# An eight-phase depthwise convolution with staged transfers in the second layer of a two-layer decoder trunk on eight cores

## The chip, the cores and the metric

The kernel runs on the 8 cores of one Trainium2 chip. Each core takes one prompt sequence of 2048 tokens and 16 of the 128 single-token sample rows; nothing is exchanged between the cores. The metric is the time on the device of the slowest core, in microseconds (us), as a median over runs.

## What is computed

The reference, cut to its two layers (the model width is 1024; the prompt batch is 8 x 2048 tokens):

```python
def even_layer(h, ...):                      # layer 0
    q, k, v, g, a_low, hb, gate_b, gate_c, z_b = _split(h @ w_in, EVEN_SPLITS)
    ...                                      # gated linear attention, 4 heads, chunks
    y, new_buf = causal_dwconv(gate_c * hb, buf, w_sconv)      # width 3
    y = gate_b * y * jax.nn.silu(z_b)
    out = jnp.concatenate([o, y], axis=-1) @ w_out

def odd_layer(h, buf, ...):                  # layer 1
    a, a_gate, z = jnp.split(h @ w_in + b_in, 3, axis=-1)
    u = a * jax.nn.sigmoid(a_gate)
    y, new_buf = causal_dwconv(u, buf, w_dw)                   # width 31
    y = jax.nn.silu(layernorm(y + b_dw, ln_g, ln_b)) * jax.nn.silu(z)
    return y @ w_out + b_out, new_buf
```

Before each layer stands an RMSNorm, after each a residual sum, and at the end a last RMSNorm. The layer norm of layer 1 is taken over the 1024 channels of a token. Outputs are the rows `y` and `ys`, and the new states of both layers.

## The kernel before

Five hand-written instruction streams (PE, ACT, DVE, POOL and SP) meet at semaphores; each engine runs its list in the order in which the functions issue it, so this order sets everything. Three parts follow each other.

**Part 1** (`p1_steps`, `pe_piece`) is the short convolution of layer 0. **Part 2** (`pe_P2` and its sisters) walks through 16 chunks of 128 tokens, with attention, the output projection of layer 0, and the transposed normed input `hT` of layer 1. Both stay as they are, but for the places named below.

**Part 3** is layer 1 (`pe_C`, `act_C`, `dve_C`, `pool_C`, `sp_C`), in two halves.

*The steps.* For each of 8 groups of 128 channels, `pe_cproj(c, b)` makes the two projections for 5 pieces of 416 (the last 400) tokens, 16 matmuls a piece. ACT takes the sigmoid of one (line 1249), and DVE multiplies (`dve_u`, line 1590) into `uc`. The depthwise convolution runs on PE: `uc` is written with 4 phases of the token number apart, goes out to DRAM (`ud`, SP line 454) and comes back as `X` (line 459) with 4 phases x 32 channels on the 128 partitions. A group of 32 channels then needs 9 matmuls of 128x128 on 512 columns (`pe_conv`, line 912), 4 groups in a step. Their weights `Wcv` are built by POOL from the taps `wtap` (line 574), 7 buffers. ACT adds the bias into `ystage` (line 1259) and squares into `yst` (1262), DVE casts into `yst` (1597), and PE sums value and square over the channels with the matrix `phase` (`pe_stat`, line 924). `ystage` goes out to `yd` (SP line 463). In step c PE does the 5 pieces of c and then the four convolutions of group c-1.

*The tail.* From the sums come mean and variance of a token (`var`, `rsl`, `nmr`); `pe_bc` (line 950) spreads them over the partitions with the matrix `row`. For each of 4 blocks of 512 tokens `pe_z` (936) makes the gate, ACT its silu (`szc`, 1218); `yd` comes back as `ybl` (SP line 511); `dve_ln` (1637, 1641) norms; ACT takes the silu (`sl`, 1226); POOL multiplies (`ycT`, 586); `pe_cout` (955, 957) projects, with the bias as a matmul on one row; `dve_add` (1660) adds the residual row in `xo`; ACT sums squares (`act_fin`, 1234); `dve_fin` (1665) scales; SP writes `y` (491). The sample tokens' small path (`czs`, `sts`, `couts`) runs inside this order.

Of the kernel before, what the change touches and what calls it, by code (L numbers as in the profile page):

```python
# [15 lines left out]
NS = 16  # L16
# [12 lines left out]
    ("bdwg", [128, 32], F32), ("wtap", [128, 32, 36], F32), ("scct", [128, 8, 16, 30], F32),  # L29
    ("lng", [128, 8], F32), ("lnb", [128, 8], F32), ("binc", [128, 24], F32),  # L30
    ("bout", [1, 1024], F32), ("fgbc", [128, 1024], F32), ("quad", [128, 2, 256], F32),
    ("c_identb", [128, 128], BF16), ("c_identf", [128, 128], F32), ("c_trib", [128, 128], BF16),
    ("c_eye32", [128, 32], F32), ("c_phase", [128, 128], BF16), ("c_row", [128, 4, 128], F32),
# [7 lines left out]
          ("bdw", [128, 8]), ("bdwg", [128, 32]), ("lng", [128, 8]), ("lnb", [128, 8]), ("binc", [128, 24])]  # L41
# [15 lines left out]
def build_nc():  # L57
# [9 lines left out]
    ud = nc.dram_tensor("ud", [8, 128, 4, 512], BF16, kind="Internal").ap()  # L67
    yd = nc.dram_tensor("yd", [128, 8, 4, 512], F32, kind="Internal").ap()
# [28 lines left out]
    xo = [rr[:, i * 1024:(i + 1) * 1024] for i in range(8)]  # L97
# [109 lines left out]
    uc = [sb("uc%d" % i, [128, 4, 512], BF16, esC1) for i in range(2)]
    sg = [sb("sg%d" % i, [128, 416], F32, esC1) for i in range(2)]
    esC1.close()
    esC2 = ExitStack()  # L210
    szc = [sb("szc%d" % i, [128, 512], F32, esC2) for i in range(8)]
    ycT = [sb("ycT%d" % i, [128, 8, 512], BF16, esC2) for i in range(2)]
    dd = [sb("dd%d" % i, [128, 512], F32, esC2) for i in range(2)]
    t2 = [sb("t2%d" % i, [128, 512], F32, esC2) for i in range(2)]
    sl = [sb("sl%d" % i, [128, 512], F32, esC2) for i in range(2)]
    ybl = [sb("ybl%d" % i, [128, 4, 512], F32, esC2) for i in range(3)]
    junk = sb("junk", [128, 1024], BF16, esC2)
    usTc = ycT[1][:16, 0:4, :].rearrange("p c n -> p (c n)").bitcast(F32)
    ccpb = ycT[1][:30, 4:8, :].rearrange("p c n -> p (c n)").bitcast(F32)
    esC2.close()  # L220
# [1639 lines left out]
```

## Time and profile before

| | |
|---|---|
| median of 3 runs | 1152.98 us (1152.52 to 1153.55) |
| the profiled execution | 1157.2 us, span of its slowest core 1155.4 us |
| spans of the 8 cores | 1147.3 to 1155.4 us, granted clock 0.937 to 0.941 |
| PE / DVE / ACT / POOL busy in the span | 958.5 / 546.0 / 472.1 / 178.8 us |
| HBM read and written | 107.27 MB, 40.57 MB |

The profile follows the slowest core. All times in it are counted from the start of its span, which is 1.8 us shorter than the execution's own time. Busy PE is the time in which a matmul was under way; two matmuls overlap, so the spacing of their starts, not their own length, says what one costs.

### The profile page before, as it was taken

The numbers are of one execution on the slowest core, as the hardware profiler recorded it, in microseconds if no ns is written. First come the engines' busy times: TensorE is split into PE (matmuls) and PEld (weight loads), VectorE is DVE, ScalarE is ACT, GpSimd is POOL, SyncE is SP. The second block draws the span as 40 slices with busy tenths as digits, with TensorE's granted clock in tenths as the row PEclk, the third lists the DMA queues.
The fourth block names the chain that finished last, engine by engine and source line by source line (L and its number), as shares of the span: only waits on it lengthen the run. The fifth ranks groups of instructions, "written<-read, shape, count | busy, mean of one in ns | idle before, by whom it ended". The sixth has DMA issues, their size and how long they took to land.

```text
span 1155.4 us, 17533 instructions; the slowest of 8 cores (1147.3 to 1155.4 us)
## 1 busy us (share of the span) xinstructions
PE 958.5 (83%) x5627; PEld 485.9 (42%) x5627; DVE 546.0 (47%) x969; ACT 472.1 (41%) x946; POOL 178.8 (15%) x170
## 2 busy tenths in 40 slices
PE   0368799999989999999999998707999998297976
PEld 0244455555544444444444444403444444043422
DVE  0364656555546545554344444306444431451575
ACT  2244422222246555665455644102333344345362
POOL 1000000000022122220000011402234300330340
PEclk9978899999979999999999999958999999698987
DMA  9432098770024334331111129972233335711436
GB/s 171 112 89 76 17 158 132 110 110 1 1 89 130 127 128 133 124 126 67 38 56 38 55 60 169 197 210 55 73 92 92 84 100 143 222 46 35 126 132 218
DMA packets 52453, 119.54 MB, mean 103 GB/s; under 512 B 6399, under 2 KB 28175, under 8 KB 50285
## 3 DMA queue, kind: packets, MB, share of 16 engines
q1 hardware_dynamic: 42333, 74.11, 22.2%
q0 software_dynamic: 10032, 44.31, 19.9%
q8 instruction: 48, 0.79, 0.3%
q14 instruction: 40, 0.33, 0.1%
HBM read 107.27 MB, written 40.57 MB: 128 GB/s over the span
## 4 chain that ended last, share of the span: by engine, by line
PE 66%; ACT 11%; DMA 8%; DVE 7%; issue 5%; SPq 3%; ACTq 0%; DVEq 0%; POOL 0%; POOLq 0%
PE ps L612 20%; PE ps L671 11%; PE ps L899 7%; PE ps L747 5%; PE ps L739 5%; PE ps L957 4%; PE ps L936 4%; PE ps L912 4%; DMA ud<-sb_uc 3%; SPq L410 2%; DVE sb_yst L1597 2%; DMA sb_ybl<-yd 2%; DMA sb_xr<-x 1%; DMA glap<-sb_rr 1%; ACT sb_om L1095 1%
## 5 line engine op out<-in xcount | busy, mean ns | idle before, releaser
L612 PE MATMUL ps<-sb_hT,sb_Wsc 128*128 128x416 bf16 (+1 forms) x1280 | 233.1, 346 | 1.6 <-DVE sb_hT L1318 1.6
L671 PE MATMUL ps<-sb_rr,sb_hT 128*128 128x512 bf16 x768 | 175.4, 383 | 0.0
L612 PEld LDWEIGHTS ps<-sb_hT,sb_Wsc 128*128 128x128 bf16 x1280 | 127.8, 100 | 105.4 <-issue 11.9
L899 PE MATMUL ps<-sb_hT,sb_rr 128*128 128x416 bf16 (+1 forms) x640 | 114.8, 341 | 6.4 <-DVE sb_uc L1590 6.4
L671 PEld LDWEIGHTS ps<-sb_rr,sb_hT 128*128 128x128 bf16 x768 | 74.8, 99 | 85.3 <-issue 5.6
L912 PE MATMUL ps<-sb_X,sb_Wcv 128*128 128x512 bf16 x288 | 69.0, 386 | 32.3 <-DMA sb_X<-ud 32.3
L574 POOL TENSOR_TENSOR sb_Wcv<-sb_eye,sb_wtap 128x1152 bf16<-128x1152 f32 x32 | 67.9, 2132 | 154.0 <-PE ps L912 133.3
L899 PEld LDWEIGHTS ps<-sb_hT,sb_rr 128*128 128x128 bf16 x640 | 63.0, 99 | 57.2 <-issue 8.8
L936 PE MATMUL ps<-sb_hT,sb_rr 128*128 128x512 bf16 x256 | 61.8, 402 | 25.3 <-DVE sb_szs L1705 15.4
L1597 DVE CAST sb_yst<-sb_ystage 128x512 bf16<-128x512 f32 x32 | 43.2, 1351 | 75.7 <-ACT sb_ystage L1259 74.8
L597 PE MATMUL ps<-sb_identb,sb_xn 128*128 128x128 bf16 (+1 forms) x136 | 16.1, 293 | 65.2 <-DVE sb_xn L1313 41.0
L1138 ACT ACTIVATE sb_xn<-sb_xt 128x1024 bf16<-128x1024 f32 x16 | 16.9, 1057 | 125.8 <-PE ps L772 100.7
L586 POOL TENSOR_TENSOR sb_ycT<-sb_sl,sb_szc 128x512 bf16<-128x512 f32 x32 | 44.6, 1397 | 139.1 <-ACT sb_sl L1226 118.6
L957 PE MATMUL ps<-sb_rr,sb_ycT 128*128 128x512 bf16 x256 | 65.8, 403 | 0.0
L1590 DVE SCALAR_TENSOR_TENSOR sb_uc<-ps,sb_c_binc,sb_sg 128x416 bf16<-128x416 f32 (+1 forms) x40 | 37.5, 942 | 57.0 <-ACT sb_sg L1249 57.0
L1249 ACT ACTIVATE sb_sg<-ps,sb_c_binc 128x416 f32<-128x416 f32 (+1 forms) x40 | 24.2, 604 | 94.5 <-PE ps L899 94.5
L739 PE MATMUL ps<-sb_Wob,sb_yT 128*128 128x512 bf16 x256 | 61.4, 383 | 0.0
L747 PE MATMUL ps<-sb_rr,sb_omTf 128*128 128x512 bf16 x256 | 58.7, 383 | 0.0
L912 PEld LDWEIGHTS ps<-sb_X,sb_Wcv 128*128 128x128 bf16 x288 | 28.5, 99 | 67.3 <-issue 35.2
L1039 ACT COPY sb_rr<-ps 128x416 f32<-128x416 f32 (+1 forms) x40 | 20.1, 503 | 85.0 <-PE ps L612 85.0
L1343 DVE SCALAR_TENSOR_TENSOR sb_tb<-sb_ub,sb_c_wsT,sb_tb 128x416 f32<-128x416 f32 (+1 forms) x40 | 25.8, 645 | 61.0 <-ACT sb_tb L1043 61.0
L1259 ACT ACTIVATE sb_ystage<-ps,sb_c_bdwg 128x512 f32<-128x512 f32 x32 | 22.0, 687 | 75.6 <-PE ps L912 75.6
(241 smaller groups left out, 1325.7 us busy)
## 6 DMA issues: line engine op xcount, KB each, us to landing
sb_xr<-x SPq DMA_DIRECT2D x16, 512.0 KB, 4.7
sb_Wsc<-w_sc POOLq DMA_DIRECT2D x8, 1024.0 KB, 12.4
sb_xt<-x SPq DMA_DIRECT2D x16, 512.0 KB, 4.4
sb_s0r<-sgla POOLq DMA_DIRECT2D x32, 256.0 KB, 3.3
glas<-sb_s0r POOLq DMA_DIRECT2D x32, 256.0 KB, 3.1
x1d<-sb_xt SPq DMA_DIRECT2D x16, 512.0 KB, 2.8
yd<-sb_ystage SPq DMA_DIRECT2D x32, 256.0 KB, 4.3
sb_rr<-x1d SPq DMA_DIRECT2D x16, 512.0 KB, 8.7
```

What stands on the lines that cost most here:

```text
L574: pool.tensor_tensor(out=Wcv[g % 7][:].rearrange("k m (p c) -> k (m p) c", p=4), in0=eye32[:].rearrange("k (o c) -> k o c", o=1).broadcast ...
L586: pool.tensor_tensor(out=ycT[b % 2][:, c, :], in0=sl[k % 2][:], in1=szc[c][:], op=ALU.mult).then_inc(S("pool_ycT"), 1)
L612: mm = pe.matmul(bk(key)[:, :n], Wsc[c % 3][:, kc, g, :], hT[:, kc, 416 * b:416 * b + n], start=(kc == 0), stop=(kc == 7))
L671: mm = pe.matmul(bk((nm, t))[:nt(t), :], hT[:, kc, col0(t):col0(t) + nt(t)], WG[nm][:, kc, :], start=(kc == 0), stop=(kc == 7))
L739: pe.matmul(bk(key)[:], yT[:, c, col0(t):col0(t) + 128], Wob[:, c, n * 512:(n + 1) * 512], start=(c == 0), stop=False)
L747: mm = pe.matmul(bk(key)[:], omTf[:, kc * 128:(kc + 1) * 128], Wot[:, kc, n * 512:(n + 1) * 512], start=False, stop=(kc == 7))
L899: mm = pe.matmul(bk(key)[:, :n], Wab[c][:, kc, g, :], hT[:, kc, 416 * b:416 * b + n], start=(kc == 0), stop=(kc == 7))
L912: mm = pe.matmul(bk(key)[:], Wcv[g % 7][:, m, :], X[c % 2][:, g % 4, 8 - m:520 - m], start=(m == 0), stop=(m == 8))
L936: mm = pe.matmul(bk(key)[:], Wz[:, c, kc, :], hT[:, kc, 512 * b:512 * (b + 1)], start=(kc == 0), stop=(kc == 7))
L957: mm = pe.matmul(bk(key)[:ntok, :], lhs[:, c, :], Woc[:, c, n * 512:(n + 1) * 512], start=False, stop=(c == 7))
L1590: dve.scalar_tensor_tensor(out=uc[c % 2][:, :, 104 * b:104 * b + np_ // 4], in0=pa[:, :np_].rearrange("k (n p) -> k p n", p=4), scalar=bia ...
L1597: dve.tensor_copy(out=yst[g % 2][:, 0, :], in_=ystage[(g // 4) % 2][:, g % 4, :]).then_inc(S("dve_yst"), 1)
```

## The change

Part 3 is rewritten; in parts 1 and 2 only the copy of the old convolution state (`ccs`, 1.9 MB, DRAM to DRAM) comes new, moved from part 3 to the start of part 2 on SP, and one semaphore is shared.

- 8 phases x 16 channels on the partitions in place of 4 x 32. A group of 16 channels needs 5 matmuls on 256 columns; two groups fill a bank (`pe_conv(y)`, 32 pairs, 10 matmuls each). POOL builds 64 sets of weights, each 128x640 in place of 32 of 128x1152; 8 buffers.
- The pair's result is biased by DVE (`dve_y`) and read from SBUF twice by ACT (`act_y`: copy, square). `pe_stat(y)` is 4 matmuls with 32 columns of weights on 256 columns, at the four 32-row strips of one bank, a pair or two later than the convolution. Three banks take turns for the pairs in place of two.
- `X` comes in 8 transfers of 16 partitions, `ystage` goes out in 8 of 128 KB (4 of 256 KB before). `ybl` comes in 4 transfers per half block, into the memory of `ystage` (2 buffers in place of 3).
- Loads are staged: `row`, `quad`, `wdT`, `scct` no longer stand ahead of `ud` of step 0; `w_z` and `w_oc` are issued by POOL inside the list of weight builds. A residual row is loaded in each step, and POOL adds the output bias to the first 8, so half of the bias matmuls go.
- The sample taps are 8 pairs of DVE instructions (480 elements each) spread over steps 1 to 4, in place of one block of 9 after step 1.
- In the tail PE does 8 gate products, the small sums and transposes, the last four pairs, 6 more gate products, and only then the first spreading; the norm of block b+1 runs beside the output projection of block b.

Core of the diff:

```diff
-        sp.dma_start(out=wtap[:], in_=D["wtap"]).then_inc(S("wtap_in"), 16)
-        sp.dma_start(out=row[:], in_=D["c_row"]).then_inc(S("row_in"), 16)
-        sp.dma_start(out=quad[:], in_=D["quad"]).then_inc(S("quad_in"), 16)
-        sp.dma_start(out=wdT[:], in_=D["wdT"]).then_inc(S("wdT_in"), 16)
-        sp.dma_start(out=phase[:], in_=D["c_phase"]).then_inc(S("phase_in"), 16)
-        sp.dma_start(out=scct[:], in_=D["scct"]).then_inc(S("scct_in"), 16)
+        sp.dma_start(out=eye16, in_=D["c_eye16"]).then_inc(S("wtap_in"), 16)
+        sp.dma_start(out=wtap, in_=D["wtap"]).then_inc(S("wtap_in"), 16)
+        sp.dma_start(out=phase, in_=D["c_phase"]).then_inc(S("phase_in"), 16)
         sp.wait_ge(S("out_glap"), 16)
-        sp.dma_start(out=fgbc, in_=D["fgbc"]).then_inc(S("fg_in"), 16)
-        sp.dma_start(out=D["ccs"][:, 0:29, :], in_=D["scc"][:, 1:30, :]).then_inc(S("out_ccs"), 16)
+        sp.dma_start(out=bobc, in_=D["bobc"]).then_inc(S("bobc_in"), 16)
...
-                for r in range(4):
-                    sp.dma_start(out=X[c % 2][32 * r:32 * r + 32, :, 8:520], in_=ud[c].rearrange("(g q) r n -> q r g n", g=4)[:, r]).then_inc(S("x_cv%d" % (c % 2)), 16)
+                for r in range(8):
+                    sp.dma_start(out=X[c % 2][16 * r:16 * r + 16, :, 4:260], in_=ud[c].rearrange("(g q) r n -> q r g n", g=8)[:, r]).then_inc(S("x_cv%d" % (c % 2)), 16)
+                if c == 0:
+                    sp.dma_start(out=wdT, in_=D["wdT"]).then_inc(S("wdT_in"), 16)
+                    sp.dma_start(out=scct, in_=D["scct"]).then_inc(S("scct_in"), 16)
...
-        for m in range(9):
-            mm = pe.matmul(bk(key)[:], Wcv[g % 7][:, m, :], X[c % 2][:, g % 4, 8 - m:520 - m], start=(m == 0), stop=(m == 8))
+        for i in range(2):
+            g = 2 * y + i
+            pe.wait_ge(S("pool_wcv"), g + 1)
+            for m in range(5):
+                mm = pe.matmul(bk(key)[:, 256 * i:256 * (i + 1)], Wcv[g % 8][:, m, :], X[c % 2][:, g % 8, 4 - m:260 - m], start=(m == 0), stop=(m == 4))
...
+        for a in range(2):
+            for i in range(2):
+                k = 32 * (2 * a + i)
+                mm = pe.matmul(bk("st")[k:k + 32, 0:256], phase, yst[y % 2][:, a, 256 * i:256 * (i + 1)], start=(y == 0), stop=(y == 31))
...
+                pe_cproj(c, b)
+                if c > 0 and b == 4:
+                    for y in range(4 * c - 4, 4 * c):
+                        pe_conv(y)
+                        if y >= 2:
+                            pe_stat(y - 2)
...
+        pe_bc(1)
+        pe_cout_b(0)
+        pe_bc(2)
+        for k in range(20, 32):
+            pe_z(k)
+        pe_bc(3)
...
+        if L < 2:
+            for i in range(2):
+                sp.wait_ge(S("y_out%d" % i), 128 * 4)
+        else:
+            sp.wait_ge(S("dve_t2"), 4 * (L - 2) + 4)
+        for c in range(4):
+            sp.dma_start(out=ybl[L % 2][:, c, :].rearrange("k (p n) -> k p n", p=4),
+                         in_=yd[b % 2, 4 * h + c, :, :, 128 * (b // 2):128 * (b // 2 + 1)]).then_inc(S("yb_in%d" % (L % 2)), 16)
```

PE, one step of part 3 (its five pieces, then the four convolutions of the group before) in the kernel before; `sb_hT,sb_rr` is the projection, `sb_X,sb_Wcv` the convolution, `sb_yst,sb_phase` the sums:

```order
L899 MATMUL ps<-sb_hT,sb_rr 128x416 x64
L899 MATMUL ps<-sb_hT,sb_rr 128x400 x16
L912 MATMUL ps<-sb_X,sb_Wcv 128x512 x9
L924 MATMUL ps<-sb_yst,sb_phase 128x512 x2
L912 MATMUL ps<-sb_X,sb_Wcv 128x512 x9
L924 MATMUL ps<-sb_yst,sb_phase 128x512 x2
```

and in the changed one, where all buffers of part 3 are one tile `sb_cc`:

```order
L930 MATMUL ps<-sb_hT,sb_rr 128x416 x64
L930 MATMUL ps<-sb_hT,sb_rr 128x400 x16
L945 MATMUL ps<-sb_cc 128x256 x10
L957 MATMUL ps<-sb_cc 32x256 x4
L945 MATMUL ps<-sb_cc 128x256 x10
L957 MATMUL ps<-sb_cc 32x256 x4
```

The pieces stand as before; each convolution is 10 matmuls of half the width, each sum 4 matmuls of a quarter of the output rows.

PE, from the last convolution to the first output product, changed kernel (L977 gate product, L966 sums spread to all phases, L994 `pe_bc`, L1058 the sample gates, L1003 the output projection):

```order
L945 MATMUL ps<-sb_cc 128x256 x10
L957 MATMUL ps<-sb_cc 32x256 x4
L977 MATMUL ps<-sb_hT,sb_rr 128x512 x16
L957 MATMUL ps<-sb_cc 32x256 x8
L977 MATMUL ps<-sb_hT,sb_rr 128x512 x8
L966 MATMUL ps<-sb_cc 128x256 x2
L977 MATMUL ps<-sb_hT,sb_rr 128x512 x24
L994 MATMUL ps<-sb_cc 128x128 x8
L977 MATMUL ps<-sb_hT,sb_rr 128x512 x48
L1058 MATMUL ps<-sb_hT,sb_rr 128x16 x64
L994 MATMUL ps<-sb_cc 128x128 x8
L1003 MATMUL ps<-sb_rr,sb_cc 128x512 x64
```

The first spreading moved behind six gate products that follow the last convolution, and the second one ahead of the first output projection.

SP, the same place of the changed kernel (the last `ystage` out to `yd`, the first two half blocks back, then `row`, which `pe_bc` needs):

```order
L475 DMA yd<-sb_cc 16x8x256 x16
L531 DMA sb_cc<-yd 128x4x128 x8
L479 DMA sb_cc<-c_row 128x1024
L482 DMA ccs<-sb_cc 16x1024
L483 DMA ccp<-sb_cc 30x1024
L485 DMA sb_rr<-fgbc 128x1024
```

Before, `row` was the second transfer of part 3; now it stands behind eight transfers of `yd`.

## Rows read from the trace of the kernel before

**Rows 1.** Windows, stage by stage (us; busy of each engine, PEclk, DMA share, GB/s).
```profile
823.00:945.00 122.00, 118.22 (x618) 59.47 (x617) 54.43 (x55) 39.45 (x64) 37.39 (x18) 1.00 0.34 86
...
991.00:1122.00 131.00, 105.13 (x490) 45.56 (x490) 69.87 (x104) 60.57 (x91) 43.05 (x32) 0.89 0.35 99
```
**Rows 2.** Timeline, SP's queue and PE, at the first convolution (start, length).
```profile
734.75 0.55 SPq L454 DMA_DIRECT2D ud<-sb_uc  x1
772.31 1.76 SPq L459 DMA_DIRECT2D sb_X<-ud  x4
778.20 5.75 PE L912 MATMUL ps<-sb_X,sb_Wcv 128*128 128x512 bf16 x18 [32.34 <-DMA sb_X<-ud]
```
**Rows 3.** Chain of waits, the five pieces of two steps in a row (start, length, what).
```profile
847.65 13.96 PE ps L899 x80
...
872.32 13.96 PE ps L899 x80
```
**Rows 4.** Timeline, from the last convolutions to the first norm.
```profile
945.54 7.07 PE L936 MATMUL ps<-sb_hT,sb_rr 128*128 128x512 bf16 x32
...
969.30 5.30 PE L936 MATMUL ps<-sb_hT,sb_rr 128*128 128x512 bf16 x16 [3.10 <-DVE sb_nmr L1697]
...
990.77 0.69 DVE L1637 TENSOR_TENSOR sb_dd<-sb_ybl,ps 128x512 f32<-128x512 f32 x1 [21.02 <-DMA sb_ybl<-yd]
```
**Rows 5.** Chain of waits: two output products, then the end.
```profile
1034.33 1.83 PE ps L957 x8
1036.48 1.83 PE ps L957 x8
...
1146.99 3.67 DVE sb_rr L1665 x3
```
**Rows 6.** DMA issues of the whole kernel: count, KB each, median us to landing.
```profile
ud<-sb_uc SPq DMA_DIRECT2D x8, 512.0 KB, 2.6
sb_X<-ud SPq DMA_DIRECT2D x32, 128.0 KB, 3.3
```
**Rows 7.** Timeline of PE, part 2: 256-column matmuls, then four on 32-column weights.
```profile
699.51 0.60 PE L714 MATMUL ps<-sb_vbf,sb_ke 128*128 128x256 bf16 x4
...
699.95 3.62 PE L671 MATMUL ps<-sb_rr,sb_hT 128*128 128x512 bf16 x16
```
**Rows 8.** Timeline of PE, part 2: four matmuls on 32-column weights between wide ones.
```profile
373.02 0.40 PE L807 MATMUL ps<-sb_snr,sb_qaM 128*32 128x256 bf16 x4 [0.83 <-ACT sb_snr L1129]
373.35 4.92 PE L671 MATMUL ps<-sb_rr,sb_hT 128*128 128x512 bf16 x22
```
**Rows 9.** Timeline, start of a step's convolutions and DVE's last product.
```profile
836.78 2.11 PE L912 MATMUL ps<-sb_X,sb_Wcv 128*128 128x512 bf16 x9
...
838.10 0.89 DVE L1590 SCALAR_TENSOR_TENSOR sb_uc<-ps,sb_c_binc,sb_sg 128x384 bf16<-128x384 f32 x1
```
**Rows 10.** Groups by line: busy us, mean ns, idle before.
```profile
L574 POOL TENSOR_TENSOR sb_Wcv<-sb_eye,sb_wtap 128x1152 bf16<-128x1152 f32 x32 | 67.9, 2132 | 154.0 <-PE ps L912 133.3 <-DMA sb_wtap<-wtap 20.7
L586 POOL TENSOR_TENSOR sb_ycT<-sb_sl,sb_szc 128x512 bf16<-128x512 f32 x32 | 44.6, 1397 | 139.1 <-ACT sb_sl L1226 118.6 <-DMA ccp<-sb_ycT 20.3
L1660 DVE TENSOR_TENSOR sb_rr<-ps,sb_rr 128x512 f32<-128x512 f32 x32 | 22.0, 689 | 26.1 <-PE ps L957 16.9 <-DMA sb_rr<-x1d 8.6 <-issue 0.4
L1129 ACT CAST sb_snr<-sb_s0r 128x512 bf16<-128x512 f32 x32 | 18.2, 618 | 0.0
L1665 DVE SCALAR_TENSOR_TENSOR sb_rr<-sb_rr,sb_rstd 128x1024 f32<-128x1024 f32 x16 | 20.1, 1277 | 0.0
```
**Rows 11.** Timeline of DVE beside a busy POOL, then beside an idle one.
```profile
1002.50 1.20 DVE L1645 TENSOR_TENSOR sb_ysw<-sb_yss,sb_rsl 128x128 f32<-128x128 f32 x1
...
1005.26 0.29 DVE L1649 TENSOR_TENSOR sb_ysw<-sb_ysw,sb_c_lng 128x128 f32<-128x128 f32 x1
```
**Rows 12.** SP's queue, issues of ystage in one step.
```profile
848.09 2.85 SPq L463 DMA_DIRECT2D yd<-sb_ystage  x4
```
**Rows 13.** Windows, 25 us with a full DMA queue: the last two columns are DMA share and GB/s.
```profile
975.00:1000.00 25.00, 9.62 (x88) 5.39 (x84) 8.33 (x14) 4.69 (x7) 5.71 (x5) 0.73 0.92 253
```

More of the change, by code:

```diff
@@ L213, in build_nc @@
[L213 to L220, printed above, removed]
+    cc = sb("cc", [128, 26392], F32, esC)
@@ L913, in pe_conv, with pe_stat @@
         mm.then_inc(*fills(key))
[L915 to L917 removed]
+    def pe_stat(y):
+        if y == 0:
             pe.wait_ge(S("phase_in"), 16)
[L919 to L928 removed]
@@ new lines, in pe_C @@
+        pe_z(9)
+        pe_stat(30)
+        pe_stat(31)
+        pe_z(10)
+        pe_comb()
+        for k in range(11, 14):
+            pe_z(k)
+        pe_bc(0)
+        for k in range(14, 20):
+            pe_z(k)
+        pe.wait_ge(*is_free("czs"))
+        for c in range(8):
+            for kc in range(8):
+                mm = pe.matmul(bk("czs")[:, 16 * c:16 * c + 16], Wz[:, c, kc, :], hT[:, kc, TOK:TOK + NS], start=(kc == 0), stop=(kc == 7))
+        mm.then_inc(*fills("czs"))
+        pe_bc(1)
@@ new lines, in pe_C @@
+        pe_cout_b(0)
+        pe_bc(2)
+        for k in range(20, 32):
+            pe_z(k)
+        pe_bc(3)
+        pe.wait_ge(S("dve_ycTs"), 1)
+        pe.wait_ge(*is_free("couts"))
+        for c in range(8):
+            for j in range(4):
+                mm = pe.matmul(bk("couts")[32 * j:32 * j + 32, 0:256], ycTs[:, c, :], Woc[:, c, 256 * j:256 * (j + 1)], start=(c == 0), stop=(c == 7))
+        mm.then_inc(*fills("couts"))
+        pe_cout_b(1)
+        pe_xq(1)
+        pe_cout_b(2)
@@ new lines, in act_C @@
+                k = 5 * c + b
+                n = 400 if b == 4 else 416
+                act.wait_ge(*is_full(("cg", c, b)))
+                if k >= 2:
+                    act.wait_ge(*is_read(("ca", (k - 2) // 5, (k - 2) % 5)))
+                act.activation(out=sg[k % 2][:, :n], in_=bk(("cg", c, b))[:, :n], func=AF.Sigmoid, bias=sm["binc"][:, 8 + c:9 + c]).then_inc(*reads_out(("cg", c, b)))
+                if c > 0 and b == 4:
+                    for y in range(4 * c - 4, 4 * c):
+                        act_y(y)
@@ L1305, in fin_no @@
+        for i in range(4):
+            act_sq(12 + i)
+            act_fin(6 + i, 12 + i, 13 + i)
     def fin_no(q):
-        return q if q < 4 else q + 1
+        return q if q < 5 else q + 1
     def dve_x(t):
```

781 lines of the change are left out of this document (409 added, 372 removed).

## The prediction

> **What bounds the kernel now.** I read the busy time by stages first. Up to 716 us the change adds one copy and nothing else, so all of the answer lies in part 3, from 716 to 1155.4. There PE is busy 118.2 of 122 us in the steps from 823 to 945, and 105.1 of 131 us in the tail, at a mean clock of 0.89 [rows 1]: the steps are bound by PE's own work, the tail partly by others. Then I read who waits last in each stage. The first convolution waits 32.34 us for `X`: `ud` is issued at 734.75, but SP can issue `X` only at 772.31, since `ud` stands behind the loads of the sample state and `w_oc` in the DMA queues [rows 2]. A later step lasts 872.32 - 847.65 = 24.67 us, 13.96 of them the five pieces, so 10.71 the four convolutions with their sums [rows 3]. The tail begins at 945.5, the first norm only at 990.77, and DVE had waited 21.02 us for `ybl`; 16 matmuls of gate products took 5.30 us after an idle stretch, where half of 32 in 7.07 us would be 3.5, so a stop of 3 us costs PE 1.8 more [rows 4]. Output products start 2.15 us apart, and the last DVE instruction ends at 1150.66, 4.7 us before the end [rows 5].
>
> The sum is made on the profiled execution (span 1155.4 us, 1157.2 with what lies around it); the median of the runs shown is 1153.0, 4.2 less. I carry the difference over to the median.
>
> **First wait.** With `row`, `quad`, `wdT`, `scct`, `ccs`, `w_z` and `w_oc` gone from its front, `ud` has only `bobc` and the larger `wtap` (1.3 MB) before it, both issued before 730. It should land as it does elsewhere, in 2.6 us, and `X` in 3.3 us after its issue [rows 6]: 734.8 + 2.6 + 8 issues of 0.44 [rows 2] + 3.3 = 744.2. The pieces of step 1 end at 745.9. The 32.3 us go. Bounds: 0 left, or up to 10 if `wtap` is as late as before.
>
> **The steps.** A convolution matmul of 256 columns costs 0.44/4 = 0.11 us [rows 7]; ten cost 1.07. Nine of 512 columns cost 9 x 0.216. The four sums cost 373.35 - 373.02 = 0.33 us for a group of four on 32 columns of weights [rows 8]. The Trainium skill, TensorEngine Tiling (Array Packing), Key Properties, says that tiles work in parallel but that a switch of mode drains the engine: it speaks against sums spread between convolutions, and by its parallel tiles alone a group would take 0.11. The row has both, so I take 0.33; with 0.11 the sum would be 7 us lower. PE's own work is 4 x (1.07 + 0.33) = 5.6 us. The third sum of a block waits, though: DVE takes the first pair only after its last product, which ends 838.99 - 836.78 = 2.2 us after the convolutions' start [rows 9]; then 0.69 (DVE), 2 x 0.62 (ACT from SBUF) [rows 10] and about 0.3 of signals give 4.4, where PE is there at 3.9. Block: 5.6 + 0.6 = 6.2 us.
>
> DVE's casts and ACT's two reads of PSUM give way to one DVE and two ACT instructions a pair; neither engine was full. POOL builds 8 sets a step. By elements one costs 2132 x 640/1152 = 1184 ns, by instruction 2132 [rows 10]; I take 1.2, as the row is long against any fixed part. With a residual row (twice the 1.27 to 1.40 of a 512-element product, 2.6) that is 12 us, or 20 at the upper bound, in a step of 20.2. The taps move off one place into 8. A DVE instruction on two SBUF operands took 1.20 us beside a busy POOL and 0.29 after it [rows 11]. A pair of taps is then 1.2 to 3.6 us, where DVE has 1.9 free in a piece and PE's banks give 1.1 more: I take 1.5 us in all. The Trainium skill, GPSIMD Engine Reference, Key points, says that DVE with two SBUF inputs contends with POOL; if each tap were held for a whole weight build, it would be 5 us in place of 1.5. `X` of step 1 now stands behind `scct` and beside `w_z`: 0 to 6 us late, I take 2.
>
> From 745.9 to the tail: 7 blocks x 6.2 + 6 x 13.96 + 3.5 = 130.7 us, against 199.6 (745.9 to 945.5). **-68.9**, the first wait in it.
>
> **Tail, to the first norm.** 8 gate products 13.8; small sums and transposes 2.3; four pairs to the last matmul 5.3; bias 0.8; 8 issues of `yd` at about 0.5 (0.44 by `X`, 0.71 by a `yd` of twice the size [rows 12]) 4.1; landing 4.3. Then two half blocks and `row`, 2.5 MB, at the 253 GB/s of a full queue [rows 13] and 2 us to start: 12 us. `row` is the last, and `pe_bc(0)` needs it; PE has done its gate products 9 us earlier, and its clock will be low: 3.6. Sum 46.2 against 45.2 (945.5 to 990.8): **+1**. What the change gains by PE's order it gives back to this queue. Bounds -8 (PE never waits) and +8 (other traffic in the queue, as in DVE's wait of 21 us [rows 4]).
>
> **From the first norm to the end.** DVE sets the pace. First norm of 8: 11.7 (990.8 to 1002.5 [rows 4, 11]), or 1.46 each. Sample gates and their norm, then two of the next: 6.2. Eight additions (0.69) and six norms: 14.6. ACT's squares, logarithm, table load: 3.3. Four times a scaling (1.28) and two norms: 17.1. Sample sums: 1.5. Eight times addition and norm: 17.1. Then the third output product of block 2 needs a bank that ACT reads only after its sums of block 1: 4.6. Five products 2.15 apart 10.8; a low clock 1.8; the last block 17.2. Tail: 0.8, four scalings 4.9, 4.7. Sum 116.3 against 164.6 (990.8 to 1155.4): **-48.3**. PE's own work in it is 102 us, with the end behind the last product 112: the floor. The 16 bias matmuls that go (0.32 us each in their gaps) are in it. Ceiling: 10 more, if each scaling is held by POOL as in [rows 11].
>
> **Copy of the old state in part 2**: 1.9 MB beside transfers that fill a third of the DMA time; 0 to 3, I take 1.
>
> **Sum**: -68.9 + 1 - 48.3 + 1 = -115.2. Span 1040.2; median 1153.0 - 115.2 = **1038**.
>
> **Rivals.** *PE is hardly held.* The queue at the tail is quicker, taps and `X` cost nothing: -3.5 - 8 - 4 = about 1022. For it: in most steps PE waited for nothing [rows 1]. Chance 0.11.
>
> *The tail's chain is longer.* `ybl`, `row` and the bank wait fall worse: +8 and +10, so 1048 to 1058. For it: the wait of 21 us before the first norm [rows 4]; the new chain is as long as the old. Chance 0.15.
>
> *Steps bound by POOL or by transfers.* At 2.13 us a set POOL needs 8 x 2.13 + 2.6 + waits = 21.5: +1.3 a step, and conflicts with DVE on top; or `X` comes late in each step: 1055 to 1090. Against it: the build by elements needs 12 of 20 us, and `X` is there 7 us early. Chance 0.09.
>
> *Slower than before: small transfers in a row.* A step now issues 16 transfers of 128 KB on one queue, next to `ud`. If one held the queue for p, a step is 16p + 5. It decides from p = 1 us, and costs the whole 115 us at 20.2 + 115/7 = 36.6 = 16p + 5, p = 2.0 us. If they did not overlap at all (p = 3.3), the step is 58 us and the kernel 1038 + 7 x 38 = 1304. Against it: four `X` go out in 1.76 us, and each lands in 3.3 [rows 2, 6]. The Trainium skill, DMA: Bandwidth & Descriptors, has a fixed cost of about 2 us for a DMA, most of it completion; were it paid by one after the other, p would be an estimated 2.3 us and the kernel about 30 us slower than before. The rows show the overlap. Chance 0.04.
>
> *It doesn't do what it says*: `X` of step 0 still waits, now for `wtap`: up to +10, in my range.
>
> **Numbers.** The forecast, 1026 to 1050, has 0.61. The range takes in the first rival and the second, and the near end of the third: 1020 to 1063. About 0.2% (2.3 us) is what a measurement can tell from no change. Only the fourth rival can be slower, and 0.01 of its 0.04 lies at its point of decision: faster 0.96, same 0.01, slower 0.03.
>
> **What would show it.** First convolution before 750; from one step's pieces to the next 20.2 us; starts of four sum matmuls and the next convolution 0.33 apart; PE idle about 9 us before the first spreading, released by the load of `row`; first norm 46 us after the first gate product; the end 116 us later. Steps of over 22 us, with POOL's builds over 1.8 us or PE waiting for `X`, would make it wrong, as would a DVE that stands between norms.

## The result and the profile after

The changed kernel takes 1065.7 us (median, 1064.65 to 1066.63), the kernel before 1152.95 in the same comparison: ratio 0.9243, 95% interval 0.9227 to 0.9259. It is 87.3 us faster. The forecast was 1038, a gain of 115 us, and its range 1020 to 1063: the direction and most of the gain came, 27.7 us of it did not. Here and below, executions in which the cores of one die ran at a lower granted clock than the others are left out of every median and ratio.

To see where, I cut every core's profile at five events: the first matmul of part 2, the transposition of the normed rows that opens part 3 (two of them, the first counts), the first convolution, the first gate product of the tail, and DVE's first norm. Each stage is the difference of two starts in the timeline; the last one ends at the span's end.

| stage, us | before, mean of cores | forecast | changed, mean | changed, slowest core |
|---|---|---|---|---|
| part 2 | 398.3 | 399.4 | 400.8 | 402.9 |
| to the first convolution | 59.7 | 29.8 | 44.6 | 46.7 |
| steps, to the tail | 167.4 | 130.7 | 125.8 | 126.9 |
| to the first norm | 44.5 | 46.2 | 46.7 | 48.4 |
| first norm to the end | 164.0 | 116.3 | 125.2 | 124.7 |

The forecast stands on core 2 of the kernel before, whose spans differ from the mean by up to 2.4 us. So three stages miss on the slowest core: the first convolution by 17, the end by 8, part 2 by 3.5. The first norm is 2 late, and the steps came out 4 better. Together that is 27; as part 2 also began 2 us earlier on this core than on core 2 before, the span is 25 longer than forecast (1065.1 against 1040.2).

By the means of the cores the gain of 91 us is 15 in the first stage, 42 in the steps and 39 in the end, less 5 in the other two. A run below has the staged loads alone on the kernel before. No run has the eight phases or the order of the tail alone, so what each of those is worth rests on this table.

First the windows of the changed kernel (busy of each engine, PEclk, DMA share, GB/s), against [rows 1]:

```profile
746.00:778.00 32.00, 20.36 (x120) 11.81 (x121) 12.02 (x18) 6.79 (x12) 11.48 (x12) 0.74 0.45 135
778.00:823.00 45.00, 44.69 (x303) 26.64 (x302) 25.48 (x34) 16.02 (x28) 31.00 (x27) 1.00 0.78 168
...
880.00:945.00 65.00, 53.20 (x334) 30.08 (x332) 20.94 (x31) 29.83 (x48) 15.98 (x11) 0.92 0.45 117
...
991.00:1065.00 74.00, 57.90 (x276) 23.96 (x274) 47.68 (x62) 31.38 (x62) 16.09 (x13) 0.89 0.51 180
```

The steps from 778 are full: PE 44.7 of 45 us. Twelve us of PE are missing between 746 and 778, another twelve in the tail, 16 after 991. The timeline of the first of these places, SP's queue, then DVE, then PE (start, length):

```profile
736.68 0.33 SPq L458 DMA_DIRECT2D ud<-sb_cc  x1
739.34 3.65 SPq L463 DMA_DIRECT2D sb_cc<-ud  x8
...
743.51 0.43 SPq L466 DMA_DIRECT2D sb_cc<-scct  x1
```
```profile
754.48 0.66 DVE L1689 TENSOR_TENSOR sb_cc<-sb_cc 128x480 f32<-128x480 f32 x1 [15.58 <-DMA sb_cc<-scct]
```
```profile
756.90 8.38 PE L930 MATMUL ps<-sb_hT,sb_rr 128*128 128x416 bf16 x32 [14.20 <-DVE sb_cc L1664]
765.11 3.45 PE L945 MATMUL ps<-sb_cc 128*128 128x256 bf16 x30
```

`ud` and `X` are early, as forecast ([rows 2] had `X` issued at 772.31). But DVE's first pair of sample taps now stands behind the first product of step 1, and its data `scct` was issued at 743.5. DVE waits 15.6 us for it; the projections' banks stay full behind DVE, PE waits 14.2 us and then runs 32 matmuls in 8.38 us at a mean granted clock of 0.66 (0.50 just before), where 32 such matmuls take 5.8 at 1.00. All of it lies ahead of the first convolution.

The tail, PE and DVE (L977 gate products, L994 the spreading, L1715 the norm), against [rows 4]:

```profile
891.98 13.99 PE L977 MATMUL ps<-sb_hT,sb_rr 128*128 128x512 bf16 x64
...
936.63 3.58 PE L994 MATMUL ps<-sb_cc 128*128 128x128 f32 x16 [11.30 <-DMA sb_cc<-c_row]
```
```profile
940.39 0.69 DVE L1715 TENSOR_TENSOR sb_cc<-sb_cc,ps 128x512 f32<-128x512 f32 x1 [16.19 <-PE ps L994]
```

That is the wait for `row` that the forecast named, 11.3 us in place of 9. After the norm of block 2, DVE, then PE:

```profile
1008.38 0.68 DVE L1715 TENSOR_TENSOR sb_cc<-sb_cc,ps 128x512 f32<-128x512 f32 x1
1014.35 0.69 DVE L1719 TENSOR_TENSOR sb_cc<-sb_cc,ps 128x512 f32<-128x512 f32 x1 [5.29 <-ACT sb_cc L1282]
```
```profile
1015.79 0.58 PE L1001 MATMUL ps<-sb_cc,sb_trib 1*128 1x512 bf16 x1 [4.21 <-DVE sb_rr L1742]
...
1025.47 0.37 PE L1001 MATMUL ps<-sb_cc,sb_trib 1*128 1x512 bf16 x1 [0.36 <-ACT sb_rstd L1370]
```
```profile
997.47 13.99 PE L1003 MATMUL ps<-sb_rr,sb_cc 128*128 128x512 bf16 x64
```
```profile
POOL sb_cc L618 <- PE ps L1003: 11.5, 1, 11.5
```

The first of the last two rows is the whole of block 1's output products. The other, of the waits, says who began it: POOL may not write `ycT` of block 3 before the last output product of block 1 has read the same memory, and waits 11.5 us. ACT's silu then has no buffer, DVE's norm waits 5.3 us for ACT, the additions stand behind that norm, and PE's products wait for the additions. The last product of block 1 ends at 1011.5, the fourth of block 2 starts 14.0 us later, where three at 2.15 would be 6.5.

### The profile page after: what moved, and what is told of

The parts are those of the page before. It is cut to its first block, busy times and chain, and to the rows that moved or that the text cites. A ratio compares the mean times of both kernels' runs of the same rounds, so it can differ in the third digit from the quotient of the medians.

```text
span 1065.1 us, 17917 instructions; the slowest of 8 cores (1053.2 to 1065.1 us)
## 1 busy us (share of the span) xinstructions
PE 913.6 (86%) x5711; PEld 485.6 (46%) x5711; DVE 535.9 (50%) x978; ACT 464.5 (44%) x954; POOL 207.6 (19%) x210
## 4 chain that ended last, share of the span: by engine, by line
PE 65%; ACT 10%; DMA 9%; SPq 6%; issue 5%; DVE 4%; POOL 1%; ACTq 0%; DVEq 0%; POOLq 0%
PE ps L643 21%; PE ps L702 11%; PE ps L930 6%; PE ps L1003 5%; PE ps L778 5%; PE ps L770 5%; PE ps L977 4%; SPq L475 2%; DMA ud<-sb_cc 2%; DMA glas<-sb_s0r 2%; DMA sb_c_binc<-binc 2%; PE ps L945 1%; SPq L416 1%; SPq L463 1%; ACT L1195 1%
## 5 line engine op out<-in xcount | busy, mean ns | idle before, releaser
L643 PEld LDWEIGHTS ps<-sb_hT,sb_Wsc 128*128 128x128 bf16 x1280 | 127.3, 100 | 104.3 <-issue 10.1
L702 PEld LDWEIGHTS ps<-sb_rr,sb_hT 128*128 128x128 bf16 x768 | 75.5, 99 | 87.3 <-issue 8.9
L592 POOL TENSOR_TENSOR sb_cc<-sb_cc 128x640 bf16<-128x640 f32 x64 | 79.3, 1274 | 102.6 <-PE ps L945 66.3
L1193 ACT ACTIVATE sb_xn<-sb_xt 128x1024 bf16<-128x1024 f32 x16 | 16.9, 1057 | 117.1 <-PE ps L803 100.7
L1315 ACT ACTIVATE sb_cc<-ps,sb_c_binc 128x416 f32<-128x416 f32 (+1 forms) x40 | 24.2, 604 | 95.6 <-PE ps L930 95.5
L1003 PE MATMUL ps<-sb_rr,sb_cc 128*128 128x512 bf16 x256 | 62.5, 399 | 2.6 <-POOL sb_cc L618 2.6
L1664 DVE SCALAR_TENSOR_TENSOR sb_cc<-ps,sb_c_binc,sb_cc 128x416 bf16<-128x416 f32 (+1 forms) x40 | 37.9, 949 | 52.5 <-ACT sb_cc L1315 52.4
L543 POOL DMA_DIRECT2D sb_s0r<-sgla x32 | 22.7, 710 | 183.9 <-DVE sb_yT L1431 85.8
L618 POOL TENSOR_TENSOR sb_cc<-sb_cc 128x512 bf16<-128x512 f32 x32 | 43.0, 1352 | 77.7 <-ACT sb_cc L1282 65.3
L977 PE MATMUL ps<-sb_hT,sb_rr 128*128 128x512 bf16 x256 | 56.3, 379 | 0.0
L1096 ACT ACTIVATE sb_szb<-ps 128x416 f32<-128x416 f32 (+1 forms) x40 | 20.6, 514 | 78.6 <-PE ps L643 78.6
L1529 DVE TENSOR_TENSOR sb_xt<-ps,sb_xt 128x512 f32<-128x512 f32 x32 | 22.1, 692 | 60.8 <-PE ps L778 60.8
L538 POOL DMA_DIRECT2D sb_Wsc<-w_sc x8 | 4.4, 556 | 221.6 <-PE ps L643 220.7
```

The costliest lines, as they stand in the source:

```text
L592: pool.tensor_tensor(out=Wcv[g % 8].rearrange("k m (p c) -> k (m p) c", p=8), in0=eye16.rearrange("k (o c) -> k o c", o=1).broadcast_to([1 ...
L618: pool.tensor_tensor(out=ycT[b % 2][:, c, :], in0=sl[k % 2], in1=szc[u % 10][:, 512 * (b % 2):512 * (b % 2 + 1)], op=ALU.mult).then_inc(S( ...
L643: mm = pe.matmul(bk(key)[:, :n], Wsc[c % 3][:, kc, g, :], hT[:, kc, 416 * b:416 * b + n], start=(kc == 0), stop=(kc == 7))
L702: mm = pe.matmul(bk((nm, t))[:nt(t), :], hT[:, kc, col0(t):col0(t) + nt(t)], WG[nm][:, kc, :], start=(kc == 0), stop=(kc == 7))
L977: mm = pe.matmul(bk(key)[:], Wz[:, c, kc, :], hT[:, kc, 1024 * h + 512 * j:1024 * h + 512 * (j + 1)], start=(kc == 0), stop=(kc == 7))
L1003: mm = pe.matmul(bk(key)[:], ycT[b % 2][:, c, 128 * p:128 * (p + 1)], Woc[:, c, n * 512:(n + 1) * 512], start=(b < 2 and c == 0), stop=(c ...
```

## The experiments

The kernel before ran beside each run. Besides the ratio, the table gives it times 1152.95, so that all stand on one footing; "against" is the difference from the changed kernel.

| run | ratio (95% interval) | us | against |
|---|---|---|---|
| changed kernel | 0.9243 (0.9227 to 0.9259) | 1065.7 | |
| taps in steps 2 to 5 | 0.9187 (0.9159 to 0.9215) | 1059.2 | -6.5 |
| `row` earlier | 0.9178 (0.9138 to 0.9219) | 1058.2 | -7.5 |
| state copy in chunk 10 | 0.9220 (0.9199 to 0.9241) | 1063.0 | -2.7 |
| own `ycT` for block 3 | 0.9224 (0.9192 to 0.9257) | 1063.5 | -2.2 |
| the same and own bank for `xq` | 0.9194 (0.9160 to 0.9228) | 1060.0 | -5.7 |
| kernel before, loads staged | 0.9743 (0.9723 to 0.9764) | 1123.3 | |
| sums issued twice | 0.9293 (0.9258 to 0.9329) | 1071.4 | +5.7 |
| convolutions spread | 0.9466 (0.9445 to 0.9486) | 1091.4 | +25.7 |
| taps and loads | 0.9091 (0.9063 to 0.9120) | 1048.1 | -17.6 |
| all five | 0.8890 (0.8877 to 0.8903) | 1025.0 | -40.7 |
| all five, copy back in chunk 0 | 0.8924 (0.8906 to 0.8942) | 1028.9 | -36.8 |
| all five, convolutions spread | 0.9334 (0.9311 to 0.9357) | 1076.2 | +10.5 |

The intervals are some 2 to 5 us wide each way, as wide as some of the effects; the stages of the profiles are sharper, since an edit moves one stage and leaves the others mostly within 2 us. Means of the eight cores:

| run | part 2 | first conv. | steps | first norm | end |
|---|---|---|---|---|---|
| changed kernel | 400.8 | 44.6 | 125.8 | 46.7 | 125.2 |
| taps | 399.4 | 29.8 | 131.2 | 46.5 | 125.1 |
| `row` | 400.0 | 44.7 | 125.8 | 36.9 | 124.5 |
| copy | 398.4 | 46.5 | 126.6 | 46.7 | 125.1 |
| `ycT` | 401.5 | 46.5 | 127.3 | 46.7 | 121.4 |
| `ycT`, `xq` | 400.0 | 45.4 | 126.6 | 46.5 | 117.7 |
| sums twice | 400.8 | 46.1 | 131.8 | 47.5 | 125.5 |
| taps and loads | 400.1 | 29.7 | 125.1 | 47.2 | 126.4 |
| all five | 398.2 | 29.8 | 125.2 | 37.5 | 117.2 |
| all five, copy back | 400.5 | 29.7 | 125.2 | 38.4 | 117.1 |
| spread | 400.1 | 28.3 | 166.2 | 47.0 | 125.4 |
| all five, spread | 398.2 | 28.3 | 171.0 | 36.9 | 116.4 |
| before, staged | 398.4 | 29.7 | 168.9 | 44.8 | 163.8 |

**The taps.**
```diff
-                if 1 <= c < 5 and b < 2:
-                    dve_taps_s(2 * c - 2 + b)
+                if 2 <= c < 6 and b < 2:
+                    dve_taps_s(2 * c - 4 + b)
```


> The eight pairs of sample taps stand in steps 2 to 5 in place of 1 to 4. Theory (DVE's queue is held by the load of `scct`): in step 1 PE no longer waits 14.2 us for a DVE product, nor has it 32 matmuls at the low clock (8.4 us for 5.7); the kernel gains 14 to 17 us against the changed one, about 1050. Rival (the loads themselves are the bound: `X` of step 1, `w_z` and `scct` share the queues, and PE would next wait for `X` or for a set of weights): step 1 still has a wait of 8 us or more, now ahead of its first convolution, and the gain is under 6.

The wait in step 1 is gone on every core, and the stage falls to 29.8 us, the forecast's number. But 5.4 us come back in the steps, up to 10.6 on one core. There, SP's queue and PE:

```profile
750.40 0.33 SPq L458 DMA_DIRECT2D ud<-sb_cc  x1
759.33 5.17 SPq L463 DMA_DIRECT2D sb_cc<-ud  x8
```
```profile
777.73 2.29 PE L945 MATMUL ps<-sb_cc 128*128 128x256 bf16 x10 [9.64 <-DMA sb_cc<-ud]
```

`ud` lands only 8.9 us after its issue, behind `scct`; `X` then meets the eight transfers of `w_z`. In the changed kernel these loads ran during PE's stall. Theory and rival both held in part: the first for the stage, the second for what followed. The gain of 6.5 lies between their two numbers.

**Taps and loads.**
```diff
-                    sp.dma_start(out=scct, in_=D["scct"]).then_inc(S("scct_in"), 16)
+                if c < 4:
+                    for k in range(2 * c, 2 * c + 2):
+                        sp.dma_start(out=scct[:, k], in_=D["scct"][:, k]).then_inc(S(("scct_in", "out_glap", "x1_row0", "x1_row1")[c]), 16)
...
-            if g == 15:
+            if g in (23, 31, 39, 47):
...
-                for c in range(8):
+                for c in range((g - 23) // 4, (g - 23) // 4 + 2):
...
-            if g == 31:
+            if g == 55:
```


> The run with the taps in steps 2 to 5, and now the loads spread: `scct` in pieces of two channel groups behind `X` of steps 0 to 3, `quad` and `comb` behind step 4, `w_z` two pieces each after the 24th, 32nd, 40th and 48th set of weights, `w_oc` after the 56th. Theory (what the moved taps lost again, 5.4 us mean and 10.6 at most between the first convolution and the tail, is `X` behind `scct` and beside `w_z`): that stretch is 125.5 to 126.5 us on every core, no wait for `X` over 1 us, and the kernel is 4 to 8 us below the run with the taps alone, 14 to 17 below the changed kernel. Rival (`X` waits for the 64 KB transfers of `yd` and `X` themselves): the waits for `X` stay at 2 us or more on half of the cores.

The theory, and a little more than it said: 125.1 us in the steps, one wait for `X` in eight cores (0.5 us), and 17.6 us below the changed kernel (14 to 17 expected), 11 below the run with the taps alone (4 to 8).

**`row`.**
```diff
+            if c == 8:
+                sp.wait_ge(S("pool_wcv"), 64)
+                sp.dma_start(out=row, in_=D["c_row"]).then_inc(S("row_in"), 16)
```


> `row` is loaded before the last ystage goes out, once POOL has read all taps, in place of behind the eight transfers of `ybl`. Theory (PE waits 11.3 us for `row` alone, as it is last in the queue): the spreading starts right after the gate products, near 11 us earlier, and DVE's first norm then waits a little for the first half block: gain 8 to 11 us, about 1056. Rival (the queue is the bound whatever stands last in it): `row` now delays the `yd` transfers or `ybl`, DVE waits for `ybl` at the first norm in place of PE for `row`, and the gain is 0 to 4.

The stage is 9.8 us shorter, the kernel 7.5. PE waits no more (925.78 is the spreading, right behind the gate products); what is late next is `ybl`, for which DVE waits 4.9 us:

```profile
925.78 1.95 PE L996 MATMUL ps<-sb_cc 128*128 128x128 f32 x16
```
```profile
929.69 0.69 DVE L1717 TENSOR_TENSOR sb_cc<-sb_cc,ps 128x512 f32<-128x512 f32 x1 [4.89 <-DMA sb_cc<-yd]
```

**The copy of the old state.** `ccs` is issued at `t == 10` of part 2's loop.

> The copy of the old state (1.9 MB) is issued in chunk 10 of part 2, where the DMA share is 0.12, in place of before chunk 0. Theory (the copy delays the other loads of part 2 by up to 4.5 us on the cores that end last): part 2, from its first matmul to the last transposition, is 398.4 us on every core as in the kernel before, where it was 398.3 to 402.9, and the kernel gains 3.5 to 4.5 us. Rival (differences between cores that have nothing to do with the copy, or the copy costs as much where it is now): part 2 stays at 399 to 403 on some cores and the gain is under 1.

Part 2 is 398.3 to 398.5 us on all cores, so the copy was what made it 398.3 to 402.9. In the changed kernel a 256 KB transfer of the sample states beside it took 11.64 us, where the median is 3.1. But on core 3 it took 10.5, and part 2 was 398.3 there, so the path by which the copy costs time is not shown. The whole gained only 2.7 us, within its interval, as the next stage was 1.9 longer. That left open whether it is worth anything, which the last run settles.

**Memory of `ycT`, bank of `xq`.** Gate buffers 6 and 7 are free from block 1 on and just as large.
```diff
+    ycT = [v.bitcast(BF16).rearrange("p (c n) -> p c n", c=8) for v in (regY, regB[:, 6144:8192], regY, regB[:, 2048:4096])]
...
-                if c == 0 and b >= 2:
-                    pool.wait_ge(*is_full(("cout", b - 2, 3, 1)))
+                if c == 0 and b == 2:
+                    pool.wait_ge(*is_full(("cout", 0, 3, 1)))
+                if c == 0 and b == 3:
+                    pool.wait_ge(S("pool_ycT"), 16)
```


> The gated rows `ycT` of the last block go to a memory of their own (gate buffers that are free by then), so POOL no longer waits for the last product of block 1. Theory (POOL's wait of 11.5 us there stops ACT's silu, then DVE's norm 5.3 us, then the additions behind it and PE's banks): the wait of 5.3 us in DVE's list goes, products of block 2 start earlier, gain 4 to 5 us. Rival (the bank that the sum of squares of the sample rows holds, released by ACT at 1025.5, is the bound, so the wait only moves there): gain under 1.5.

DVE's wait is gone and the end is 3.8 us shorter. The total shows it badly: part 2 and the waits for `X` were longer on the slowest cores of this run. What holds PE next is the bank of `xq`, and behind it eight matmuls take 2.36 us in place of 1.90, at a granted clock of 0.80:

```profile
1026.57 0.37 PE L1003 MATMUL ps<-sb_cc,sb_trib 1*128 1x512 bf16 x1 [2.32 <-ACT sb_rstd L1372]
1026.88 2.36 PE L1005 MATMUL ps<-sb_rr,sb_cc 128*128 128x512 bf16 x8
```

> The own memory for `ycT` of the last block, and the sum for the sample rows (`xq`) in bank 4, which the norms have left, in place of one of the four banks of the output products. Theory (with POOL's wait gone, the fourth product of block 2 waits 2.3 us for the bank of `xq`, and 32 matmuls after it run at a low clock): the four products follow each other 2.15 us apart, and from the first norm to the end it is 3 to 4 us less than with the memory alone, 118 in place of 121.4. Rival (DVE's additions and ACT's squares and logarithm are late anyway, so another bank holds the same product): under 1 us less.

Another 3.7 us: 117.7. The products then follow each other 2.15 us apart to the end.

**The kernel before with its loads staged.** `wdT`, `scct`, `quad` and `row` behind `X` of step 0, `fgbc` and the copy behind step 2, `w_z` and `w_oc` inside the weight builds.

> The kernel before, with its loads staged alone: `wdT`, `scct`, `quad`, `row` behind `X` of step 0, `fgbc` and the state copy behind `X` of step 2, `w_z` after the eighth and `w_oc` after the sixteenth set of weights. Theory (the first convolution waits only for loads that stand ahead of it): from the last transposition of part 2 to the first convolution about 30 us in place of 62, later steps 0 to 10 us longer by waits for `X` as in the run with the taps moved, total 22 to 32 us below the kernel before. Rival (with 4 phases and large transfers the queue stays full, so the wait moves to steps 1 and 2 in full): gain under 12.

28.9 us of the medians (1127.2 against 1156.1): the first convolution comes at 29.7 us in place of 59.7, and the steps are 1.5 longer. In the old order the sample taps are one block after step 1. In the kernel before this block held PE for 5.7 us; here its first half meets POOL's builds, takes 8.49 us in place of 4.63, and the block holds PE for 9. The kernel before, PE, then this run, DVE and PE:

```profile
802.09 10.20 PE L899 MATMUL ps<-sb_hT,sb_rr 128*128 128x416 bf16 x48 [5.70 <-DVE sb_uc L1590]
```
```profile
758.15 8.49 DVE L1616 TENSOR_TENSOR sb_scct<-sb_scct,sb_wdT 128x480 f32<-128x480 f32 x8
766.75 4.15 DVE L1619 TENSOR_REDUCE sb_yss<-sb_scct 128x128 f32<-128x3840 f32 x1
```
```profile
771.89 10.58 PE L903 MATMUL ps<-sb_hT,sb_rr 128*128 128x416 bf16 x48 [9.05 <-DVE sb_uc L1594]
```

**The sums twice**, with weights of 1/2048.

> Each group of four sum matmuls is issued twice, with the weights halved to 1/2048, so the sums are the same. Theory (the four column tiles run beside each other, and what a group costs above that, 0.23 us from its start to the next convolution, is the change between shapes of weights): four more cost 0.11 us, the steps grow by 0.4 to 0.5 us each, the kernel by 3 to 4. Rival (the matmuls run one after the other and 0.23 us is their issue alone): four more cost 0.23 to 0.43 us, the steps grow by 0.9 to 1.7 us, the kernel by 7 to 14.

Starts of PE around two groups of eight, and two of four in the changed kernel:

```profile
815.73 0.40 PE L957 MATMUL ps<-sb_cc 128*32 128x256 bf16 x8
816.07 1.27 PE L945 MATMUL ps<-sb_cc 128*128 128x256 bf16 x10
817.26 0.40 PE L957 MATMUL ps<-sb_cc 128*32 128x256 bf16 x8
817.60 1.27 PE L945 MATMUL ps<-sb_cc 128*128 128x256 bf16 x10
```
```profile
886.91 0.29 PE L957 MATMUL ps<-sb_cc 128*32 128x256 bf16 x4
887.14 1.27 PE L945 MATMUL ps<-sb_cc 128*128 128x256 bf16 x10
888.34 0.29 PE L957 MATMUL ps<-sb_cc 128*32 128x256 bf16 x4
888.56 1.27 PE L945 MATMUL ps<-sb_cc 128*128 128x256 bf16 x10
```

From one convolution to the next are 1.53 us with eight sum matmuls and 1.42 with four: four more cost 0.11, as much as one 256-column matmul, so the four strips run beside each other. Ten matmuls of a convolution, 0.11 each, are 1.10 of the 1.42. A group of sums thus costs 0.32 in all, 0.21 of it not its own work. From its start to the next convolution one sees only 0.23; the other 0.1 stands in front of it, as the sums start 1.20 and not 1.10 after the convolution. The kernel grew by 5.7 us, in neither range. A step grew by 0.22 only (20.10 against 19.88): four groups are 0.44 longer, but the wait of the third sum, 0.22, is gone. Step 2 was 4.8 longer on every core: PE waited 2.7 us for DVE, and its clock fell, as a tap of 0.65 us took 4.85. DVE, then POOL:

```profile
775.47 4.85 DVE L1689 TENSOR_TENSOR sb_cc<-sb_cc 128x480 f32<-128x480 f32 x1
```
```profile
773.11 4.31 POOL L599 DMA_DIRECT2D sb_rr<-w_z  x8
777.38 2.42 POOL L585 TENSOR_TENSOR sb_rr<-sb_rr 128x1024 f32<-128x1024 f32 x1
```

**The convolutions spread** over the step: one behind the third piece, one behind the fourth, two behind the fifth, on the changed kernel and on the version with all five edits.

> The convolutions of a step stand one behind the third piece, one behind the fourth and two behind the fifth, in place of all four behind the fifth. Theory (PE is bound by its own work in the steps, and the order is worth only the waits for the sums, 0.15 to 0.75 us a step): first convolution to the tail 125.8 us less 1 to 3, kernel 1 to 3 us faster. Rival (`X` lands late in a step, so a convolution after the third piece waits for it where one after the fifth doesn't): PE shows waits for `X` of 1 us or more in several steps, and the kernel is 3 to 10 us slower.

> The version with all five edits, and its convolutions behind the third, fourth and fifth piece as in the spread run. There PE waited 25.5 us for `X` (mean of the cores), which may be the loads in `X`'s way or the order itself. Theory (the order: DVE's last product of a group, `ud` 2.6, eight issues of `X` 3.6 and its landing 2.8 us come to some 9.4 us, where the third piece of the next step ends after 8.6; the loads made the rest): waits for `X` of 0.5 to 3 us a step, 5 to 20 in all, 5 to 20 us slower than all five alone. Rival (the loads were all of it): under 2 us of waits, the same time as all five alone or 1 less.

Here I was far off. PE waits 25.5 us for `X` (mean) in the first and 33.3 in the second, and both are much slower, the second by 51 us. The order alone makes waits: in the second run PE waits 2.8 to 6.0 us in step 1, where `X` lands in 2.3 to 3.5 us as usual. But the loads are not out of the way there, as I had meant them to be. POOL issues them between its builds of weights, these follow the convolutions, and with the convolutions spread the pieces of `w_z` go out while `X` is being issued. One such step, SP, POOL, then PE:

```profile
824.35 0.34 SPq L458 DMA_DIRECT2D ud<-sb_cc  x1
827.09 3.62 SPq L463 DMA_DIRECT2D sb_cc<-ud  x8
```
```profile
828.38 1.14 POOL L605 DMA_DIRECT2D sb_rr<-w_z  x2
```
```profile
824.90 8.61 PE L939 MATMUL ps<-sb_hT,sb_rr 128*128 128x416 bf16 x48
835.81 1.43 PE L959 MATMUL ps<-sb_cc 128*128 128x256 bf16 x10 [2.30 <-DMA sb_cc<-ud]
```

From the issue of `ud` to the convolution are 11.5 us, and only three pieces, 8.6 us, lie in between. The sum of 9.4 had taken 2.8 us for the landing of the last part of `X`; here it took 5.1, where without the spread it took 2.3 to 4.4. Where `w_oc` is issued in the same place, the last part of `X` lands after 12.6 to 15.5 us, and PE waits 10.6 to 14.3 us: this one wait is 12.6 of the mean 33.3. How much of the rest is the order's and how much `w_z`'s is not shown, as no run spreads the convolutions and keeps the loads clear of them. The granted clock is 0.88 to 0.91 by core from 770 to 940, against 0.99 without the spread, and the steps lose 46 us where the waits are 33. Behind all five pieces the same chain is hidden.

**All five**, then with the copy back at the start of part 2.

> All five together: taps in steps 2 to 5, loads spread, `row` before the last ystage, the state copy in chunk 10 of part 2, own memory for `ycT` and own bank for `xq`. If the stages add up as the single runs showed them, part 2 is 398.4 us, then 29.6 to the first convolution, 125.1 to the tail, 36.9 to the first norm, 118 to the end: 708 from part 2's first matmul, against 717.9 + 0 to 5 with the taps and loads alone and 733 in the changed kernel; about 1028 us, 37 less than the changed kernel. Rival (the cores, no longer staggered by the copy, ask for the same loads at once, as in the run with the copy moved, where the stage after it grew by 1.9 us; or ACT and DVE are too full after the first norm): the sum is 5 us or more above that.

> The version with all five edits, but the copy of the old state back at the start of part 2. Moving it alone gave every core 398.4 us in part 2 and yet hardly changed the kernel, since the stage behind it grew. Theory (that stage grew because the cores then wait together for `scct`, and with the loads spread nothing is left to wait for): here part 2 is 398 to 403 us by core, the later stages are as with all five, and the kernel is 3 to 4.5 us slower than with all five. Rival (the copy costs the slowest core nothing in the end): within 1 us of it.

The stages add up: 707.9 us where 708 was expected, and 1029.4 us measured, the fastest kernel of this study: 36 to 41 us below the changed one, by medians or by ratios. With the copy back, part 2 is 398.4 to 403.2 and the kernel 2.6 us (medians) to 3.9 (ratios, whose intervals just fail to meet) slower. So the copy does cost the slowest core 3 to 4 us. Moved alone it paid little, as the stage behind it lost most of what it gained: there `scct` landed 11.0 us after its issue (mean of the cores) in place of 8.9, and DVE's wait for it grew from 14.3 to 16.2. That it lands later because all cores ask for it at once is argued, not shown.

## Why the prediction was right or wrong

**First wait: the step that failed.** "The 32.3 us go" was true for `X`, and the run with the taps moved puts the first convolution at 29.6 us on seven cores, 29.8 in the forecast. What failed is the working of the taps: I priced their contention with POOL and said of `scct` only that it makes `X` of step 1 late. I did not ask when `scct` lands and what stands behind the instruction that waits for it. That it is issued behind `X` was in the text, and that the taps begin in step 1 too; put together they give the wait: it lands at 754, and DVE's first tap is due at 739. 17 of the 25 us on the profiled execution are this one wait and the clock behind it.

**Steps: near, one term too high.** 20.2 us a step forecast, 19.88 measured:

```profile
851.94 14.07 PE ps L930 x80
...
871.82 14.08 PE ps L930 x80
```

A convolution with its sums takes 1.42, where I had 1.07 + 0.33 = 1.40. That is in part luck: the 0.33 of [rows 8] counts from the sums to the next matmul alone, and its four start in two pairs 0.11 apart (the row is 0.40 long). Here all four start together (0.29 long), and 0.1 stands in front of them. The third sum waits 0.22 where I took 0.6: this is the difference of a step. POOL's builds took 1.27 where I took 1.2; the taps cost PE nothing beyond the wait above, where I took 1.5; `X` was late once, by 1.45 (2 taken). The Trainium skill, TensorEngine Tiling (Array Packing), Key Properties, has parallel tiles and a drain at a switch; the doubled sums agree with the first (0.11 for four more), and the 0.21 left over is the most that the two switches around a group can have cost.

**Small transfers in a row** did not bound a step: eight issues of `X` take 3.6 to 5 us of SP's queue and eight of `yd` 5.3 to 14.8, and PE is full. (The transfers of `X` are of 64 KB, not of 128 as the rival had it.)

**Tail: right in its mechanism.** PE waited 11.3 us for `row`, 9 forecast; first norm after 48.4, 46.2 forecast. I had named the wait and left it in the sum as the change's cost, which it was: moving that one load takes 9.8 us off the stage.

**End: 8.4 us short.** The first norms took 12.4 (11.7), the part with the four scalings 19.3 (17.1), as three of them took 2.2 us beside POOL in place of 1.28. The part with the sample gates took 7.3 (6.2). The Trainium skill, GPSIMD Engine Reference, Key points, has DVE contending with POOL where it has two SBUF inputs: the trace agrees here. Some 4 more (3.8 by the run with a memory of its own) is POOL's wait for `ycT`, a line of the kernel (`pool.wait_ge` on the last product of block b-2) that the old kernel had too. There DVE's norms of block 3 stood between the additions of block 2, when block 1's products were long done; now they stand between the additions of block 1 itself. I followed DVE's list and PE's banks, but not POOL's condition. The bank of `xq` I had: 4.6 forecast, and 3.7 is what its own bank gives. After both edits the stage is 117.7; my sum without the 4.6 would be 111.7, and its floor for PE was 112, so the rest of my sum was 6 us too low, 4 of it in the three parts above.

**Part 2**: 1 us taken for the copy, 0 to 3 as bounds; it is 0 to 4.6 by core, and the slowest core sets the time. **To the median**: I carried over the 4.2 us by which the profiled execution of before lay above its median; the changed kernel's lay 0.5 above (1066.2 against 1065.7). That is 3.7 of the 27.7; the span has 24.9, and 0.7 goes back, as less lay around the span (1.1 us, 1.8 before).

## What to carry to other kernels

For every load that is moved, write down two times: when it lands, and when the engine that needs it comes to the wait; then name what stands behind that wait on the engine. A load that nobody needs early is harmless, but an early wait for it is not, and loads moved out of one transfer's way stand in the next one's, so spread them. A load that an engine issues between its own instructions moves whenever that engine's work moves, as `w_z` did with the spread convolutions. Where a stage has just been shortened, look again at what it used to hide: a block of taps, a buffer that is shared, a copy on the slowest core.

## What was not expected of the hardware

A DVE instruction on two SBUF operands beside POOL is not slowed in proportion but held until POOL is through. Taps of 0.65 us took 1.1 to 1.2 beside weight builds of 1.27, and 1.8 beside an addition of 2.37, ending 0.5 us after it. In the run with the doubled sums one tap took 4.85 on each of the eight cores, from the middle of POOL's eight DMA issues until 0.5 us after the addition of 2.42 behind them, so the issues held it too. And the eight cores lose differently by one copy: part 2 was 398.3, 398.5, 399.3, 399.9, 401.8, 402.7, 402.8 and 402.9 us.
